# Sums of squares by group moved to VectorE, a halved first weight piece, and two transposes set apart

## What was changed

Three things are changed. For nine of the eleven normed projections ScalarE no longer sums the squares of each group with one small instruction per group; it writes the squares of a whole 128x512 tile to SBUF (`squares`), VectorE sums them by group with one reduction per tile (`group_sums`), and ScalarE makes the roots later in its order (`roots_of`); VectorE's splits and scalings are reordered around it. The first weight piece is loaded, split and multiplied in two halves, with the transposes of the second half of the input between them. In the dense stage the two transposes of a chunk are set apart by one product.

```diff
--- before.py
+++ after.py
@@ -80,6 +80,7 @@
 
 
 
+SUMMED = ("dq0", "dk0", "qr", "qn0", "kn0", "kn1", "qn1", "dq1", "dk1")
 SQUARED = ("kv", "cq", "dq0", "dk0", "qr", "qn0", "kn0", "kn1", "qn1", "dq1", "dk1")
 SCALED = ("kv", "kr", "cq", "dq0", "dk0", "qr", "qn0", "kn0", "kn1", "qn1", "dq1", "dk1")
 OPERANDS = ("KR", "dq0a", "dq0b", "dk0a", "dk0b", "qra", "qrb", "qn0a", "qn0b", "kn0a", "kn0b", "kn1a", "kn1b",
@@ -248,6 +249,7 @@
         dkT = place("dkT", [HEADS, T], base + 8 * K)
         v_diff = place("v_diff", [TT, D], base + 16 * K)
         dprob = place("dprob", [2, 2, TT, T], base + 24 * K)
+        sq = place("sq", [TT, 512], base + 24 * K)
         rop = place("rop", [2, 512], base + 28 * K)
         prob = place("prob", [2, TT, T], base + 28 * K)
         probT = place("probT", [2, TT, T], base + 32 * K)
@@ -299,6 +301,9 @@
         full = {b: sem(f"{b}_full") for b in BANKS}
         free = {b: sem(f"{b}_free") for b in BANKS}
         piece_full = [sem(f"piece_full{n}") for n in range(RAW)]
+        first_full = sem("first_full")
+        first_hi = sem("first_hi")
+        first_lo = sem("first_lo")
         piece_hi = sem("piece_hi")
         piece_lo = sem("piece_lo")
         hi_used = sem("hi_used")
@@ -319,6 +324,8 @@
         rsx_ready = sem("rsx_ready")
         h_hi_ready = sem("h_hi_ready")
         h_ready = sem("h_ready")
+        sq_ready = sem("sq_ready")
+        summed = sem("summed")
         squared = sem("squared")
         scaled = sem("scaled")
         lat_hi_ready = sem("lat_hi_ready")
@@ -403,11 +410,18 @@
         def _(sp):
             a, b = CONST["ident"]
             sp.dma_start(cst[:, a:b], const[:, a:b]).then_inc(ident_in, 16)
-            sp.dma_start(gn[:], gains).then_inc(gains_in, 16)
             rows = x_rows.rearrange("(t p) d -> p t d", p=P)
-            for half in range(2):
+
+            def load_x(half):
                 sp.dma_start(x_tok[:, :, half * 512:(half + 1) * 512], rows[:, :, half * 512:(half + 1) * 512])\
                     .then_inc(x_in[half], 16)
+
+
+            load_x(0)
+            sp.dma_start(gn[:], gains).then_inc(gains_in, 16)
+            sp.dma_start(raw[0][:, 0:PIECE // 2], w_pre[0, :, 0:PIECE // 2]).then_inc(first_full, 16)
+            load_x(1)
+            sp.dma_start(raw[0][:, PIECE // 2:], w_pre[0, :, PIECE // 2:]).then_inc(piece_full[0], 16)
 
             def load(g):
                 if g >= RAW:
@@ -415,9 +429,8 @@
                 w = width(g)
                 sp.dma_start(raw[g % RAW][:, 0:w], w_pre[g, :, 0:w]).then_inc(piece_full[g % RAW], 16)
 
-            load(0)
+            load(1)
             sp.dma_start(cst[:, b:], const[:, b:]).then_inc(const_in, 16)
-            load(1)
             for dst, src in ((lamv[:], lam_vecs), (posr[:], pos_row), (posc[:], pos_col)):
                 sp.dma_start(dst, src).then_inc(pos_in, 16)
             for g in range(2, PRE):
@@ -556,6 +569,17 @@
                         piece(g)
                     product(l, f"{name}.{t}", g, t, x, 4 * part, 4, KV_WIDTH if name == "kv" else 512,
                             first=part == 0, last=part == len(PIECES[name]) - 1, ends=t == TT - 1)
+
+                def first_piece():
+
+                    for part, ready in enumerate((first_lo, piece_lo)):
+                        pe.wait_ge(ready, 1)
+                        for t in range(TT):
+                            product(l, f"cq.{t}", at, t, h, 2 * part, 2, 512, 2 * part * 512, first=part == 0,
+                                    ends=part == 1 and t == TT - 1)
+                        if part == 0:
+                            turn_x(l, "x", 2)
+                            turn_x(l, "x", 3)
 
                 def whole(name, t):
 
@@ -624,14 +648,16 @@
                     m.then_inc(full["ctx"], 1)
 
                 if l == 0:
-                    for j in range(4):
-                        turn_x(l, "x", j)
+                    turn_x(l, "x", 0)
+                    turn_x(l, "x", 1)
                 pe.wait_ge(h_ready, h_count(l, 0, 4))
-                proj("cq", 0, 0)
-                if l:
+                if l == 0:
+                    first_piece()
+                else:
+                    proj("cq", 0, 0)
                     turn_x(l, "x", 2)
                     turn_x(l, "x", 3)
-                proj("cq", 0, 1)
+                    proj("cq", 0, 1)
                 proj("kv", 0, 0)
                 proj("kv", 0, 1)
                 pe.wait_ge(h_ready, h_count(l, 0, DB))
@@ -760,10 +786,9 @@
                     else:
                         product(l, f"ff{m}{c}.{t}", g, t, h, 0, DB, 256, first=True, last=True, ends=t == TT - 1)
 
-                def turn_hid(c):
+                def turn_hid(c, j):
                     pe.wait_ge(ff_hid, 2 * c + 2)
-                    for j in range(2 if c < FF_CHUNKS - 1 else 1):
-                        turn(l, f"h{c}.{j}", blocks_of(hid, (2 * j, 2 * j + 1)))
+                    turn(l, f"h{c}.{j}", blocks_of(hid, (2 * j, 2 * j + 1)))
 
                 def down(c, part, cols, tiles):
                     g = DENSE_AT + DENSE.index(("d", c, part))
@@ -784,10 +809,12 @@
                     in_("g", c, 0, 1)
                     if c == 0:
                         pe.wait_ge(h_ready, h_count(l, 1, DB))
+                    if c:
+                        turn_hid(c - 1, 0)
                     in_("g", c, 1, 0)
+                    in_("g", c, 1, 1)
                     if c:
-                        turn_hid(c - 1)
-                    in_("g", c, 1, 1)
+                        turn_hid(c - 1, 1)
                     for part in range(2):
                         for t in range(TT):
                             in_("u", c, part, t)
@@ -796,12 +823,13 @@
                         down(c - 1, 1, (0, 1), (0, 1))
                 c = FF_CHUNKS - 1
                 in_("g", c, 0, 0)
-                turn_hid(c - 1)
+                turn_hid(c - 1, 0)
                 in_("g", c, 0, 1)
+                turn_hid(c - 1, 1)
                 in_("u", c, 0, 0)
                 in_("u", c, 0, 1)
                 down(c - 1, 0, (0, 1), (0, 1))
-                turn_hid(c)
+                turn_hid(c, 0)
                 down(c - 1, 1, (0, 1), (0, 1))
                 down(c, 0, (0,), (0, 1))
                 down(c, 0, (1,), (0,))
@@ -997,6 +1025,11 @@
                 w = width(g)
                 A(high[g % HIGH][:, 0:w], raw[g % RAW][:, 0:w], ACT.Copy).then_inc(piece_hi, 1)
 
+            def first_hi_half(part, full_):
+                act.wait_ge(full_, 16)
+                c = slice(part * PIECE // 2, (part + 1) * PIECE // 2)
+                return A(high[0][:, c], raw[0][:, c], ACT.Copy)
+
             def turned_x(l, name, j):
                 o = of(l, f"{name}{j}")
                 for b in range(2):
@@ -1043,6 +1076,28 @@
                                       eps[:, 0:1] if name in FROM_LATENTS else epsx[:, 2 * l, t:t + 1]))
                 act.wait_ge(rsx_ready, 2 * l + 1)
                 roots(ry[:, STAT[names[0]][0]:STAT[names[-1]][1]], parts).then_inc(squared, 1)
+
+            def squares(l, name):
+
+                n = nth(SUMMED, l, name) - 1
+                if n:
+                    act.wait_ge(summed, n)
+                for t in range(TT):
+                    o = of(l, f"{name}.{t}")
+                    A(sq[:, t], o[:], ACT.Square).then_inc(sq_ready, 1)
+
+            def roots_of(l, name):
+
+                act.wait_ge(summed, nth(SUMMED, l, name))
+                act.wait_ge(rsx_ready, 2 * l + 1)
+                a, b = STAT[name]
+                per = (b - a) // TT
+                parts = []
+                for t in range(TT):
+                    c = slice(a + t * per, a + (t + 1) * per)
+                    parts.append((ss[:, c], ry[:, c], GROUP[name],
+                                  eps[:, 0:1] if name in FROM_LATENTS else epsx[:, 2 * l, t:t + 1]))
+                roots(ry[:, a:b], parts).then_inc(squared, 1)
 
             def turned_lat(l, job, at, n):
                 o = of(l, job)
@@ -1119,9 +1174,11 @@
                 turned_x(l, "x", 0)
                 turned_x(l, "x", 1)
                 if l == 0:
+                    first_hi_half(0, first_full).then_inc(first_hi, 1)
                     turned_x(l, "x", 2)
                     turned_x(l, "x", 3)
-                    for g in range(HIGH - 1):
+                    first_hi_half(1, piece_full[0]).then_inc(piece_hi, 1)
+                    for g in range(1, HIGH - 1):
                         hi(g)
                 hi(at + 3)
                 if l:
@@ -1150,29 +1207,36 @@
                 hi(at + 8)
                 turned_lat(l, "cqa", KLB, 2)
                 turned_lat(l, "cqb", KLB + 2, 2)
-                sums_of(l, "dq0")
+                squares(l, "dq0")
                 hi(at + 9)
+                roots_of(l, "dq0")
                 turned_op(l, "dq0", dqT, "dq")
                 hi(at + 10)
-                sums_of(l, "dk0")
```

(67 more changed lines are left out.)

## The computation

```python
for layer in range(DEPTH):
    h = rms_norm(x, attn_norm_g[layer])
    c_q, c_kv, k_rope, dq, dk, dv = jnp.split(h @ w_in[layer], splits, axis=-1)
    o_a = mla_attention(c_q, c_kv, k_rope, ...)    # q_nope, q_rope, k_nope = rms_norm(...) per head
    o_b = diff_attention(dq, dk, dv, ...)          # q, k = rms_norm(...) per group of 64
    g_a, g_b = jnp.split(jax.nn.sigmoid(h @ w_gate[layer]), 2, axis=-1)
    x = x + (g_a * (o_a @ w_branch_a[layer]) + g_b * (o_b @ w_branch_b[layer])) @ w_out[layer]
    h = rms_norm(x, ffn_norm_g[layer])
    x = x + (swiglu(h, ...) if layer % 2 == 0 else moe_swiglu(h, ...))
# rms_norm(x, gain) = x * rsqrt(mean(x * x) + EPS) * gain
```

## Baseline

| | |
|---|---|
| time, median of 3 runs | 1876.41 us (1873.79 to 1876.67) |
| the profiled execution | 1875.59 us, span 1873.8 us |
| TensorE matmul (PE) busy | 1798.8 us, 96% of the span |
| VectorE (DVE) busy | 1387.1 us, 74% |
| ScalarE (ACT) busy | 1206.4 us, 64% |
| chain that ended last | PE 87%, ACT 6%, DVE 3% |

### Its profile

One profiled execution on the slowest core, in us unless ns is written; L12 is line 12 of the kernel. 1 busy time (PEld: TensorE's weight loads), 2 busy tenths in 40 slices (PEclk: granted clock), 3 DMA queues, 4 the chain that ended last, 5 costly groups with the idle time before them and its releaser, 6 DMA issues.

```text
span 1873.8 us, 24244 instructions
## 1 busy us (share of the span) xinstructions
PE 1798.8 (96%) x8362; PEld 1463.4 (78%) x8362; DVE 1387.1 (74%) x1358; ACT 1206.4 (64%) x1651; POOL 0.2 (0%) x4
## 2 busy tenths in 40 slices
PE   7997999999999889997999999999999999999997
PEld 6775788777887667786887887888878878888785
DVE  7644776554476438748988888879888888898884
ACT  7854674533467546636767777767677777676772
POOL 0000000000000000000000000000000000000000
PEclk9998999999999989997999999999999999999999
DMA  7431345555454223475989988989889989899880
GB/s 270 151 119 68 126 145 180 174 185 180 146 194 148 103 80 124 156 302 229 379 345 345 376 345 343 377 314 378 344 343 379 343 343 376 313 380 344 344 339 24
DMA packets 66987, 475.82 MB, mean 254 GB/s; under 512 B 7776, under 2 KB 8032, under 8 KB 9696
## 3 DMA queue, kind: packets, MB, share of 16 engines
q1 hardware_dynamic: 66912, 474.86, 67.7%
HBM read 473.78 MB, written 1.05 MB: 253 GB/s over the span
## 4 chain that ended last, share of the span: by engine, by line
PE 87%; ACT 6%; DVE 3%; issue 1%; DVEq 1%; ACTq 1%; DMA 0%; SPq 0%
PE ps_proj L865 11%; PE ps_proj L869 11%; PE ps_proj L868 10%; PE ps_proj L491 7%; PE ps_proj L494 7%; PE ps_proj L493 7%; PE ps_score L865 5%; PE ps_score L869 5%; PE ps_score L868 5%; PE ps_ctx L485 3%; PE ps_trans L522 2%; ACT junk L1040 2%; PE ps_score L485 2%; PE ps_trans L485 2%; PE ps_score L491 2%; PE ps_score L494 1%
## 5 line engine op out<-in xcount | busy, mean ns | idle before, releaser
L1982 DVE TENSOR_TENSOR w_raw_r<-w_raw,hi 128x2048 fp32r<-128x2048 f32 x336 | 759.7, 2289 | 125.0 <-ACT hi L1328 109.5
L1328 ACT ACTIVATE hi<-w_raw 128x2048 fp32r<-128x2048 f32 x336 | 641.0, 1918 | 198.9 <-PE ps_score L869 77.9
L865 PE MATMUL ps_proj<-hi,he_hi 128*128 128x512 f32 x896 | 356.4, 398 | 1.2 <-DVE he_lo L1965 1.2
L869 PE MATMUL ps_proj<-w_raw_r,he_hi 128*128 128x512 f32 x896 | 349.5, 390 | 0.0
L868 PE MATMUL ps_proj<-hi,he_lo 128*128 128x512 f32 x896 | 348.9, 389 | 0.0
L998 ACT ACTIVATE hi<-raw 128x2048 fp32r<-128x2048 f32 (+1 forms) x115 | 217.1, 1889 | 129.2 <-PE ps_proj L493 80.6
L1439 DVE TENSOR_TENSOR raw_r<-raw,hi 128x2048 fp32r<-128x2048 f32 (+1 forms) x115 | 258.8, 2260 | 32.5 <-ACT hi L998 25.3
L491 PE MATMUL ps_proj<-hi,hT_hi 128*128 128x512 f32 (+2 forms) x512 | 206.9, 404 | 23.8 <-DVEq L1425 17.6
L494 PE MATMUL ps_proj<-raw_r,hT_hi 128*128 128x512 f32 (+2 forms) x512 | 199.1, 389 | 0.0
L493 PE MATMUL ps_proj<-hi,hT_lo 128*128 128x512 f32 (+2 forms) x512 | 198.8, 388 | 0.0
L865 PEld LDWEIGHTS ps_proj<-hi,he_hi 128*128 128x128 f32 x896 | 168.3, 188 | 36.2 <-issue 1.7
(11 more groups left out here) (295 smaller groups left out, 2048.0 us busy)
## 6 DMA issues: line engine op xcount, KB each, us to landing
w_raw<-in_w_exp SPq DMA_DIRECT2D x336, 1024.0 KB, 4.8
raw<-in_w_pre SPq DMA_DIRECT2D x111, 1024.0 KB, 4.9
raw<-in_w_pre SPq DMA_DIRECT2D x4, 640.0 KB, 6.5
x_tok<-in_x_rows SPq DMA_DIRECT2D x2, 512.0 KB, 4.5
out_rows<-x_tok SPq DMA_DIRECT2D x1, 1024.0 KB, 4.1
grow<-in_ffn_row SPq DMA_DIRECT2D x1, 512.0 KB, 5.6
cst<-in_const SPq DMA_DIRECT2D x1, 344.0 KB, 7.6
lamv<-in_lam_vecs SPq DMA_DIRECT2D x1, 256.0 KB, 8.9
```

Source lines behind the costliest of these rows:

```text
L865: m = nc.tensor.matmul(o, a_hi, w_h, start=first, stop=False)
L869: return nc.tensor.matmul(o, a_hi, w_l, start=False, stop=last)
L1328: A(w_hi[k % HS][:], w_raw[n], ACT.Copy).then_inc(gran_hi, 1)
L1982: V.tensor_tensor(w_low[k % WS], w_raw[k % WS], w_hi[k % HS][:].bitcast(F32), ALU.subtract)\
```

## Expected

TensorE was taken to bound the kernel almost everywhere. 7.5 + 5 - 3 - 1.5 = 8 us off 1876.4, with about 1 us of smaller ScalarE waits on top, gave 1867.5 us, range 1861 to 1874.

## Timing with the edit

About level: a run takes 0.39% less time than it did.

The changed kernel took 1867.56 us, median of 5 runs (1865.40 to 1868.95), beside 1876.41 us before. The medians differ by 8.9 us, or 0.5%; the ratio from all the runs is 0.9961, with a 95% interval of 0.995 to 0.9972, which is 5.3 to 9.4 us faster. The profiled span went from 1873.8 to 1863.6 us, or 10.2 us, since the profiled execution is the fastest of the five (1865.40 us).

What follows compares the result with a forecast made beforehand.

Steps and rivals of the forecast that it cites:

- the dense stage: Dense stage: second transpose of each chunk waits about 1.5 us for VectorE; one product between saves about 7.5 us.
- The late sums, dq1 and dk1: Attention, twice per layer: two whole-row squares replace 3.2 us of small ones on ScalarE; 1.3 us saved four times, 5 us.
- The other seven sums: Attention, 70 to 82 us: VectorE gets 1.4 us more sums before qn0's factors; 1.5 us lost per layer, 3 us.
- smaller waits: Smaller ScalarE waits, place not named: about 1 us saved on top of the other terms.
- The start: First product begins near 11 instead of 15.99 us, but transposes, copies and a second stall follow; about 1.5 us lost.
- The way to slower: In-order queues couple: bank waits of both layers grow 5 us each, start loses 4 us; about 1883 us, slower 0.08.

## Looking back

### Why the prediction came out right, and which of its terms did not

The forecast, 1867.5 us, met 1867.56 us. The largest term, the dense stage, was right in its mechanism and low in its size. That the total fits so closely is luck: its four terms were each off by 1 to 2 us, in ways that cancel, and the five runs alone spread from 1865.4 to 1869.0 us. Each part was measured by itself: the dense stage gave 9.3 us, all nine sums 2.3 us, and the first piece in halves lost 3.2 us, which adds up to 8.4 us beside the 8.9 us measured.

**The main cause is the dense stage.** With nothing but the two transposes of a dense chunk set apart, the kernel took 1866.9 us beside 1876.2 us, 9.3 us less and as much as the whole change. Before, TensorE waited 1.53 us in each of five chunks until ScalarE and VectorE had emptied the bank of the first transpose. In the changed kernel its list of waits has none of these, and its busy time in the dense stretch is whole (busy times of TensorE matmul and load, VectorE, ScalarE, GpSimd, then granted clock):

```profile
370.00:410.00 40.00, 40.00 (x182) 33.12 (x181) 19.11 (x14) 16.74 (x12) 0.00 (x0) 1.00 0.54 184
410.00:500.00 90.00, 90.00 (x456) 76.63 (x455) 44.35 (x28) 36.88 (x29) 0.00 (x0) 1.00 0.55 183
```

where the same stretches before had 38.47 and 85.41 us. The forecast named this mechanism and priced it at 7.5 us, the printed waits. By the starts of the matmuls it is 8.65 us: the two transposes held TensorE for 2.54 us from the first start to the next matmul and now take 0.70 us, so the gap between starts gives more than the printed wait. It also counted one product between them, which is so only for the last of the five pairs; in the others there are two. One is enough: there the second transpose starts 3.3 us after the first (489.75 and 493.06 us) without a wait, where the kernel before had them 2.1 us apart, waiting.

**The late sums, dq1 and dk1, were priced at 5 us, and gave 3.1 us** (1873.1 beside 1876.2 us, with these two alone moved; interval 0.8 to 4.1 us). ScalarE's share of the argument holds: 3.2 us of small squares became two of 0.6 us, and the exponentials end 2.7 us earlier. The failed step is the place of the roots: the forecast had them move behind the exponentials and one copy at no cost in waiting, and counted 1.3 us for each of the four waits of TensorE for the projection bank. But the copy itself waits 1.39 us for a transpose of TensorE, and VectorE 1.12 us for the roots behind it, so each wait shrank by 0.7 us, from 4.4 to 3.7. With the roots moved ahead of that copy the waits fall to 2.5 us, and that kernel, without the other parts of the change, took 1861.8 us beside 1874.6 us. About half of its further gain is the shorter waits; the rest shows in TensorE's clock, whose mean is 0.988 to 0.990 in its five runs and 0.985 or 0.986 in the eleven with the roots behind the copy.

**The other seven sums were priced at 3 us lost.** The wait of the second key-value product did grow, from 2.9 to 4.1 us in each layer, 2.4 us in all, since VectorE got 1.2 us of reductions ahead of the scaling. But all nine sums alone took 1873.9 us beside 1876.2 us, 2.3 us faster; against the 3.1 us of the late two that leaves 0.8 us lost for the seven, and the two intervals (0 to 3.4 us and 0.8 to 4.1 us faster) are too wide to tell this from none or from the 3 us. Some of it is made good: the waits for ScalarE's queue ahead of transposes fell from 4.5 to 3.0 us, 1.5 us where the forecast had 1 us of smaller waits, but 1.1 us of waits for VectorE's queue are new there.

**The start was priced at 1.5 us lost, and loses 3.2 us** (the halves alone: 1879.3 beside 1876.2 us). The steps were right as far as they went: the first product starts at 10.61 us instead of 15.99, a second wait of 3.9 us follows, and the kv products begin 1.7 us late. The missing term is VectorE behind it: it gets to the second half of the first split only after the late transposes, and all that it does next is late by 4 to 5 us, up to the scaled rows of the latents (41.26 instead of 36.87 us), for which TensorE, with the halves alone, then waits 1.1 us. Behind the wait of 3.9 us the clock fell as well (0.72 from 20 to 26 us in the changed kernel, 1.00 before). It is the place of the transposes, not the halving: with the halves kept and the transposes ahead of the first product the span was 1871.8 us, where the halves alone had 1876.0 and the kernel before 1873.8 us.

**The way to slower that the forecast named**, engines coupled through their order, is real but small: TensorE is 5.7 us late at layer 0's second key-value product, made of the start (3.1 us late there with the halves alone) and the sums (2.4 us with the sums alone), and within 0.4 us again by the end of that layer's attention. Of the 5 us made good, 1.4 us are the two shorter bank waits (3.71 instead of 4.39 us each) and 3.0 us the matmuls behind them: twelve take 4.14 and 2.62 us from the first start to the last, 4.86 us both times before. The second of these is the clock of this one execution: with the nine sums alone the same wait of 3.71 us is followed by 4.86 us.

The Trainium skill, in VectorE: DVE Perf Modes, section "The perf-mode tier table", lists tensor_reduce with the 1x mode alone, and tensor_tensor on float32 with 1x as well. The trace agrees: the reduction of 128x512 float32 took 0.68 us, the same as the 0.69 us of the tensor_tensor on 128x512 from which the forecast had its price.

### What to carry to other kernels

Look at two equal small jobs back to back that use one buffer: the second waits for the whole way through the other engines, and one block of independent work between them is worth more than the printed wait (1.7 us for a printed 1.53 us), since the gap is counted from start to start. When an engine is relieved, look at what now stands next in its order: here a copy that waits for another engine stood ahead of the roots, and moving three small instructions ahead of it gained 9.7 us, more than the 3.1 us of relieving the engine. That order was not run together with the dense part, so what the two give together is open. Work that starts earlier is worth only what the work behind it allows: with the first piece in halves and the transposes ahead, the first product started 5.2 us earlier, but VectorE's own work and the loads of the next pieces had hardly moved, and 1.1 us of the lead was left at 44 us.

### What the runs showed of the hardware that was not expected

TensorE's clock behind a wait costs a varying amount. Before, a wait of 4.39 us for a bank that ended at 147 us was followed by twelve matmuls, of which the last starts 4.86 us after the first: ten gaps are 0.43 us, the 1.2 GHz level. With the same code and a wait of 4.41 us, in the trace of the kernel with only the dense part changed, it is 4.10 us. There the clock rises to 2.4 GHz within the twelve, as its timeline of TensorE shows (start, length, what):

```profile
150.10 0.61 PE L491 MATMUL ps_proj<-hi,hT_hi 128*128 128x512 f32 x1
150.53 0.42 PE L493 MATMUL ps_proj<-hi,hT_lo 128*128 128x512 f32 x1
150.79 0.40 PE L494 MATMUL ps_proj<-raw_r,hT_hi 128*128 128x512 f32 x1
151.02 0.39 PE L491 MATMUL ps_proj<-hi,hT_hi 128*128 128x512 f32 x1
```

The starts go from 0.43 to 0.26 and 0.23 us apart. Over layer 0's attention, whose code is unchanged there, the shift against the kernel before runs from +0.85 to -1.5 us. Behind waits of 3.71 or 3.72 us the twelve matmuls took from 2.61 to 4.86 us in the traces of this case. So a shift behind a wait can't be booked to a change from one trace; the granted clock of all its runs tells more. The Trainium skill, in TensorE: Matmul & The Clock Gate, section "Wait — 56ns, not 53.3ns?", gives 426.7 ns between matmuls of 512 columns at the lower level and 215.7 ns at the higher. The trace agrees on the first (0.43 us); for the second it shows 0.23 us, a little more than the page, and the measured value decides.
